# Weight conversion from fp32 to bf16 and its writeback: all in the first tile, or spread over the first four

### What does this kernel compute?

```python
for l in range(2):                                   # DEPTH
    h = rms_norm(x, norm1_g[l])
    z = einsum('bsd,de->bse', h, w_in[l])            # 1024 -> 3584
    lru_x, lru_gate, sc_b, sc_c, sc_x = split(z)
    lru_x = causal_dwconv(lru_x, lru_conv_w[l]) + lru_conv_b[l]
    y_lru = rg_lru(lru_x, ...) * gelu(lru_gate)      # gates, then a scan over positions
    y_sc = sc_b * causal_dwconv(sc_c * sc_x, sc_conv_w[l])
    x = x + einsum('bse,ed->bsd', concat(y_lru, y_sc), w_out[l])   # 1536 -> 1024
    h = rms_norm(x, norm2_g[l])
    u = causal_dwconv(einsum('bsd,df->bsf', h, w_up[l]), ffn_conv_w[l])  # 1024 -> 6144
    gate, up = split(u)
    x = x + einsum('bsf,fd->bsd', gelu(gate) * up, w_down[l])      # 3072 -> 1024
return rms_norm(x, final_g)
```

### Which lines change?

A chunk i is now read in fp32 and cast ("direct") in tile t as long as t <= i mod 4, and written back in tile t = i mod 4 alone. So the first tile casts all 232 chunks and writes back a quarter of them; the second casts three quarters and writes back another quarter; the third casts half, the fourth a quarter, and from the fifth on all loads are bf16. A chunk that is not direct in a tile is loaded in bf16 as before. The lookahead of casts and of staging loads is the same, now counted in direct chunks.

```diff
--- before.py
+++ after.py
@@ -396,15 +396,26 @@
         T0N = len(worder) // len(tiles)
         NSTG = 4
         CA = 2
+        WBK = 4
         STG = sb("STG", [128, NSTG, 1024], F32)
         for i_ in range(NSTG):
             sc.dma_sem("stg%d" % i_)
         for i_ in range(nslot):
             sc.dma_sem("wb%d" % i_)
-        t0 = {"dma": 0, "cast": 0}
-
-        def t0_dma(c):
-            st = c % NSTG
+
+        def is_direct(i):
+            return (i // T0N) <= ((i % T0N) % WBK)
+
+        def does_wb(i):
+            t = i // T0N
+            return t == ((i % T0N) % WBK) and t < len(tiles) - 1
+
+        DIR = [i for i in range(len(worder)) if is_direct(i)]
+        dpos = {"dma": 0, "cast": 0}
+
+        def d_dma(n):
+            c = DIR[n]
+            st = n % NSTG
             pcs = w_pieces(worder[c])
             ntot = sum(pc[3] for pc in pcs)
             sc.dma("sp", "stg%d" % st,
@@ -412,8 +423,9 @@
                                                  in_=F32T[pc[0]][pc[1]:pc[1] + 128, pc[2]:pc[2] + pc[3]]) for pc in pcs],
                    writes=[("STG", st * 1024, st * 1024 + ntot)])
 
-        def t0_cast(c):
-            st = c % NSTG
+        def d_cast(n):
+            c = DIR[n]
+            st = n % NSTG
             slot = c % nslot
             pcs = w_pieces(worder[c])
             ntot = sum(pc[3] for pc in pcs)
@@ -423,35 +435,32 @@
             else:
                 sc.op("act", lambda a: a.activation(out=WR[:, slot, 0:ntot], in_=STG[:, st, 0:ntot], func=AF.Copy),
                       reads=[("STG", st * 1024, st * 1024 + ntot)], writes=[("WR", slot * 1024, slot * 1024 + ntot)])
-            if len(tiles) > 1:
+            if does_wb(c):
                 sc.dma("sp", "wb%d" % slot,
                        [lambda q, pc=pc: q.dma_start(out=B16T[pc[0]][pc[1]:pc[1] + 128, pc[2]:pc[2] + pc[3]],
                                                      in_=WR[:, slot, pc[4]:pc[4] + pc[3]]) for pc in pcs],
                        reads=[("WR", slot * 1024, slot * 1024 + ntot)],
                        writes=[dreg(pc) for pc in pcs])
 
-        def t0_advance(i):
-            target = min(T0N, i + CA + 1)
-            while t0["cast"] < target:
-                while t0["dma"] <= t0["cast"]:
-                    t0_dma(t0["dma"])
-                    t0["dma"] += 1
-                t0_cast(t0["cast"])
-                t0["cast"] += 1
-                while t0["dma"] < min(T0N, t0["cast"] + NSTG):
-                    t0_dma(t0["dma"])
-                    t0["dma"] += 1
-
-        wstate["issued"] = T0N
+        def d_advance(i):
+            while dpos["cast"] < len(DIR) and DIR[dpos["cast"]] <= i + CA:
+                while dpos["dma"] <= dpos["cast"]:
+                    d_dma(dpos["dma"])
+                    dpos["dma"] += 1
+                d_cast(dpos["cast"])
+                dpos["cast"] += 1
+                while dpos["dma"] < min(len(DIR), dpos["cast"] + NSTG):
+                    d_dma(dpos["dma"])
+                    dpos["dma"] += 1
 
         def wget(key, q=0):
             i = wstate["pos"]
             assert worder[i] == key, (worder[i], key)
             wstate["pos"] += 1
-            if i < T0N:
-                t0_advance(i)
+            d_advance(i)
             while wstate["issued"] < min(len(worder), i - q + nslot):
-                issue_load(wstate["issued"])
+                if not is_direct(wstate["issued"]):
+                    issue_load(wstate["issued"])
                 wstate["issued"] += 1
             return i % nslot
```

### What does the profiler show before the change?

How to read it: one execution, slowest core, us unless ns; L and a number is a source line. 1 busy time by engine, 2 the same in 40 slices (tenths; PEclk the granted TensorE clock), 3 DMA queues, 4 the chain that set the end, 5 groups by cost and what they waited for, 6 DMA issues and landing times.

```text
span 4029.1 us, 56415 instructions; the slowest of 8 cores (3996.5 to 4029.1 us)
## 1 busy us (share of the span) xinstructions
PE 3533.2 (88%) x16776; PEld 1648.2 (41%) x16776; DVE 2524.6 (63%) x3860; ACT 1890.7 (47%) x3034; POOL 1090.9 (27%) x1087
## 2 busy tenths in 40 slices
PE   5767768899989898989898989999899989898988
PEld 2322223444434443435344444444444444443444
DVE  4664575757565656666675757574757565656665
ACT  6425434444454535454454545444445454535353
POOL 2221222323131313232323232222223131313232
PEclk9898899999999999999999999999999999999999
DMA  7899896554545453645354545454555445453544
GB/s 227 282 314 297 262 314 206 157 158 139 151 138 174 128 157 108 205 121 164 119 169 138 164 123 172 147 158 133 157 158 147 142 148 172 129 155 121 177 130 139
DMA packets 376558, 684.53 MB, mean 170 GB/s; under 512 B 40016, under 2 KB 113872, under 8 KB 376272
## 3 DMA queue, kind: packets, MB, share of 16 engines
q1 hardware_dynamic: 375984, 679.88, 55.1%
q0 software_dynamic: 288, 1.05, 0.2%
HBM read 606.32 MB, written 75.50 MB: 169 GB/s over the span
## 4 chain that ended last, share of the span: by engine, by line
PE 59%; DVE 13%; ACT 12%; DMA 10%; issue 4%; POOL 1%; SPq 1%; DVEq 0%; ACTq 0%; POOLq 0%
PE PS L511 38%; PE PS L666 15%; PE PS L692 4%; DMA STG<-wup_t 4%; DVE HS L643 3%; DMA STG<-wdn_t 2%; DVE H L499 2%; PE PS L481 2%; ACT A L570 2%; DVE T L540 1%; ACT TH L567 1%; DVE Y L650 1%; DMA WR<-wout_b 1%; DMA STG<-wout_t 1%; ACT M L625 1%
## 5 line engine op out<-in xcount | busy, mean ns | idle before, releaser
L511 PE MATMUL PS<-H,WR 128*128 128x458 bf16 (+4 forms) x10944 | 2329.4, 369 | 207.0 <-DVE H L499 97.6
L511 PEld LDWEIGHTS PS<-H,WR 128*128 128x128 bf16 x10944 | 1083.7, 100 | 1425.2 <-issue 278.4
L723 POOL TENSOR_TENSOR ACTB<-GE,U 128x456 bf16<-128x456 f32 (+1 forms) x432 | 514.3, 1191 | 1037.7 <-DVE U L717 854.4
L666 PE MATMUL PS<-ACTB,WR 128*128 128x456 bf16 (+1 forms) x3456 | 676.0, 356 | 39.4 <-DVE WR L421 39.4
L717 DVE SCALAR_TENSOR_TENSOR G<-PS,V,G 128x456 f32<-128x456 f32 (+1 forms) x864 | 596.6, 690 | 91.4 <-ACT G L713 31.1
L717 DVE SCALAR_TENSOR_TENSOR U<-PS,V,U 128x456 f32<-128x456 f32 (+1 forms) x864 | 596.4, 690 | 79.3 <-ACT U L713 26.0
L478 ACT ACTIVATE SQ<-X 128x456 bf16<-128x456 f32 (+1 forms) x360 | 190.2, 575 | 642.3 <-DVE X L698 350.2
L666 PEld LDWEIGHTS PS<-ACTB,WR 128*128 128x128 bf16 x3456 | 335.6, 98 | 377.3 <-issue 56.8
L692 PE MATMUL PS<-Y,WR 128*128 128x456 bf16 (+1 forms) x1728 | 380.8, 375 | 104.1 <-DVE Y L650 51.6
L713 ACT ACTIVATE U<-PS,V 128x456 f32<-128x456 f32 (+1 forms) x432 | 275.6, 638 | 320.8 <-PE PS L511 317.2
L670 DVE TENSOR_TENSOR X<-PS,X 128x456 f32<-128x456 f32 (+1 forms) x144 | 90.9, 631 | 489.8 <-PE PS L666 489.8
(11 more groups left out here) (59 smaller groups left out, 1885.6 us busy)
## 6 DMA issues: line engine op xcount, KB each, us to landing
WR<-wup_b SPq DMA_DIRECT2D x768, 256.0 KB, 3.0
WR<-win_b SPq DMA_DIRECT2D x448, 256.0 KB, 2.8
WR<-wdn_b SPq DMA_DIRECT2D x256, 256.0 KB, 2.9
STG<-wup_t SPq DMA_DIRECT2D x96, 512.0 KB, 7.9
WR<-wout_b SPq DMA_DIRECT2D x128, 256.0 KB, 2.6
WR<-wdn_b SPq DMA_DIRECT2D x256, 128.0 KB, 2.2
STG<-win_t SPq DMA_DIRECT2D x56, 512.0 KB, 7.0
wup_b<-WR SPq DMA_DIRECT2D x96, 256.0 KB, 6.7
```

The lines of the kernel that those rows point to most:

```text
L511: mms.append((lambda pe, k=k: pe.matmul(PS[b][:, 0:n], lhsT=wap(slot, k), rhs=H[:, k, c0:c0 + n], start=(k == 0), stop=(k == KD - 1)), [rW ...
L666: mms.append((lambda pe, slot=slot, kk=kk, k=k: pe.matmul(PS[b][:, 0:w], lhsT=wap(slot, kk), rhs=SRC[:, k, 0:w], start=(k == 0), stop=(k = ...
L723: sc.op("pool", lambda g: g.tensor_tensor(out=ACTB[:, j, 0:w], in0=GE[:, r, 0:w], in1=U[:, r, 0:w], op=ALU.mult), reads=[r3("GE", WM, r, 0 ...
```

### What were the times without the change?

| | before |
|---|---|
| time, median of 2 runs | 4034.73 us |
| the profiled execution: its time, its span | 4030.15 us, 4029.1 us |
| PE, DVE, ACT, POOL busy | 88%, 63%, 47%, 27% of the span |
| moved by DMA | 684.53 MB: HBM read 606.32 MB, written 75.50 MB |
| staging loads (fp32) of "up", 512 KB each | x96, 7.9 us from issue to landing |
| loads of bf16 "up" chunks, 256 KB each | x768, 3.0 us |
| writebacks of "up" chunks, 256 KB each | x96, 6.7 us |

### What happened to the run time?

Change in run time: +3.2%.

The changed kernel is slower: the ratio of its time to that of the kernel before is 1.0322, with a 95% interval of 1.0301 to 1.0342, so some 130 us on 4030; the times that it rests on are 4153.59 to 4164.24 us. In the profiled execution, 4253.31 us with a span of 4252.2 us on its slowest core, cores 0 to 3 ran at a lower granted clock (0.91) than cores 4 to 7 (0.94), so rows of after are read from core 5 (span 4142.8 us; in the profile of before the same core has 4002.1 us).

The account below looks back on a forecast made before the run. DMA was taken to bound the first tile and PE the later ones. About 100 us less in the first tile against 80 to 100 more from casts on DVE and ACT gave 4018 us, between 3960 and 4070.

Parts of the forecast that it names:

- an even sum: Whole kernel: 100 us less in the first tile against 80 to 100 more in the next three; within 2% 0.82.
- The forecast of 15 us less: Whole kernel: about 15 us faster, nearly even, at 4018 us; faster by over 2% 0.11.
- ACT gets 132 more casts ... I put a third of these 128 us on the path, 40 us.: Casts on ACT, about 0.97 us each, in stages where it is only partly busy: 40 us more.
- The FFN loses its waits for DMA, about 17, after which DVE binds it.: First tile's FFN: with fewer writebacks, waits for staging loads go, about 17 us less per layer; then DVE binds.
- With 1.5, 1 and 0.5 casts of 0.8 us: FFN steps after the first tile: DVE takes 3.96, 3.56 and 3.16 us against PE's 3.15; 60 us more at most.
- casts near 0.7 us: Later FFNs' DVE casts, if they run nearer 0.7 us than 0.8: 40 us more instead of 60.
- A down projection ... 17 us less, the output projection about 15.: First tile, each layer: a quarter of the writes takes the down projection from 61 to about 44 us, output projection 15 less.
- The writebacks that came back later: Tiles after the first: the postponed writebacks fit in, since those tiles have DMA to spare.
- The other side, 4178 us with all casts on the path,: Alternative: all ACT casts and 144 extra DVE casts of the FFNs on the path, 243 us more against 100 less.

### Why was the prediction wrong?

The prediction was an even sum, 100 us less in the first tile against 80 to 100 more in the next three. Measured, the first tile gave 46 us (it ends at 587 us instead of 633 on the same core) and the next three lost 187, in all 141 on that core. The forecast of 15 us less was missed by some 156: 54 in the first tile, 63 by the casts on ACT, 16 to 36 in the later FFNs and 8 in the later down projections. The main cause of the slowdown is the place of the casts on ACT in that engine's stream: with casts of the "in" and "out" weights in tiles 1 to 3, the six mixers there take 113 us more, and with those weights converted in the first tile alone, as before the change, they take 364 us against 367 before, and the kernel 4081.78 us in its profiled execution (4113.71 in another), beside 4153.59 to 4164.24 with the whole change.

- **"ACT gets 132 more casts ... I put a third of these 128 us on the path, 40 us."** This is the step that failed most. It priced a cast by its length, 0.97 us. What counts is where it stands. A cast is emitted two chunks ahead of its matmuls, so in ACT's stream it comes after the activations of the steps before, and PE can run no more than two chunks past ACT. The mixer before the change lived on PE running far ahead: in tile 3 its eight gate projections ran in one piece of 12.6 us beside ACT's square root, where PE now waited 6.28 us in the middle of them for one cast of 1.05 us. PE's wait for casts was 15.6, 16.4 and 15.2 us in a mixer with 21, 14 and 7 casts: one cast in four chunks pins PE as well as three. With the same casts five chunks ahead the six mixers took 421 us instead of 480, and with the same casts made into a scratch tile that no matmul reads 390, against 367 before. So some 23 us are what the casts cost by being made, and up to 90 hang on PE waiting for their place; 59 of these came back by the lookahead alone. The output projections took 10 us less after the longer mixers, which leaves 103 us net where 40 were forecast.
- **A part of the mixers' loss is the clock.** While PE waited in pieces, the granted clock of tile 1's first mixer was 0.81, a mean of stretches at 1.2 and 2.4 GHz (in tile 3 it was 0.50 for 5.5 us after the wait of 6.28 us), against 0.92 before, and a projection's matmul took 415 ns against 381. PE's busy time in that mixer rose from 54.5 to 63.8 us, beside the 15.6 us of waiting.
- **"The FFN loses its waits for DMA, about 17, after which DVE binds it."** The bound was named rightly, and its size was wrong: the waits went, but each FFN gained 3 us, not 17. The casts took 1.12 us instead of the 0.80 that they took before: a step of the FFN on DVE is 2.76 + 2 x 1.12 = 5.0 us, times 24 the 120 us measured. The wait for DMA had hidden another one. In a step the second cast is held up until GpSimd's multiply is done, so that the two casts take 2.24 us; before the change the second cast often came late, but mostly within that time, and 13 of 21 pairs in the first FFN took 2.24 us there too (within 0.01), the others up to 3.03, and what they took above 2.24 adds up to 3 us. Without that multiply the cast took 0.69 us and the FFN 104. The Trainium skill, page "SBUF — State Buffer", section "SBUF: two separate sides", says that VectorE in a two-port mode and GpSimd take a shared port pair as an exclusive lock for a whole instruction, so that the other blocks. The trace agrees that one held up the other: a cast took 0.68 us or up to 1.65, and the multiply 1.53 beside casts, 1.15 without; that the cast ran in such a mode no row shows.
- **"With 1.5, 1 and 0.5 casts of 0.8 us"**, 40 to 60 us more in the FFNs of tiles 1 to 3: 76 were measured, 34 of them the same contention, which vanished with the multiply. The rest, 42, is what the forecast had for casts near 0.7 us, 40.
- **"A down projection ... 17 us less, the output projection about 15."** The down projections gave 29 us of 34, at 307 GB/s. The output projections gave 7 of 30: the window of 43 us from which they were sized began 6 us before the stage's first matmul, and by first matmuls the stage had taken 35 us on that core. The sum was too high as well: three quarters of its 3.1 MB of writebacks are worth 7 us at 325 GB/s, not 15.
- **The writebacks that came back later** did fit in, as forecast: the down projections of tiles 1 to 3 lost 8 us in all.
- **The other side, 4178 us with all casts on the path,** came near the 4160 measured, but not by its mechanism: mixers with 7 casts, 7.3 us of work, lost 15 to 16 us each, and the two FFNs of tile 3, with 24 casts, lost 4 us together.

What stays open: whether the 54 us that the mixers still lose with casts five chunks ahead would go with a longer lookahead. That was not tried; the ring of 13 slots, of which the output projection holds eight at once, sets a limit of five for this order of the program. Nor was it tried to keep one cast to a step in the FFNs alone.

### What carries over to other kernels?

Work moved onto an engine that is "only partly busy" is priced by its place in that engine's stream, not only by its length: ask what stands ahead of it there, and how far the consumer ran ahead before. A producer that costs the same wait with a third of the instances is a sign of order, and more lookahead, or a scratch destination that nobody reads, tests it. And a wait that is to be removed may have another one behind it: what it gives back is the time to the next thing that holds the engine up (here 3 us of the 17 counted on), so ask what the instruction would have met had it come on time.

### What did the hardware show that had not been expected?

A cast of 128 x 1024 on DVE and a multiply of 128 x 456 on GpSimd do not share the time, one holds up the other. A step of the first tile's FFN in the timeline of core 5 (rows of DVE, GpSimd and PE), changed kernel:

```profile
194.46 2.24 DVE L433 CAST WR<-STG 128x1024 bf16<-128x1024 f32 x2
194.62 1.53 POOL L732 TENSOR_TENSOR ACTB<-GE,U 128x456 bf16<-128x456 f32 x1 [3.28 <-DVE U L726]
195.28 3.29 PE L520 MATMUL PS<-H,WR 128*128 128x458 bf16 x16 [1.53 <-DVE WR L433]
196.61 1.41 DVE L726 SCALAR_TENSOR_TENSOR G<-PS,V,G 128x456 f32<-128x456 f32 x2
197.94 1.41 DVE L726 SCALAR_TENSOR_TENSOR U<-PS,V,U 128x456 f32<-128x456 f32 x2
```

The first cast begins, the multiply comes 0.16 us later and stretches by 0.38 us, as its 1.15 us became 1.53, and the second cast is held until the multiply is done: two casts take 2.24 us where 1.28 us were measured without the multiply. A step of the same FFN in the kernel before:

```profile
203.28 0.68 DVE L421 CAST WR<-STG 128x1024 bf16<-128x1024 f32 x1
203.44 1.53 POOL L723 TENSOR_TENSOR ACTB<-GE,U 128x456 bf16<-128x456 f32 x1 [3.29 <-DVE U L717]
...
204.82 0.69 DVE L421 CAST WR<-STG 128x1024 bf16<-128x1024 f32 x1 [0.86 <-DMA STG<-wup_t]
```

Here the second cast waits 0.86 us for its load, and the pair takes 2.23 us from start to end all the same. In no step of that FFN did a second cast beside the multiply end sooner than 0.54 us after the multiply.

A cast that stands alone in its step is not held up, only the multiply is: in tile 3 of the changed kernel, with at most one cast in a step, no cast of the first FFN took over 0.69 us. With the casts three chunks further ahead the same became true of tile 2 (683 ns a cast, FFNs of 94 and 84 us, as long as an FFN without casts). The convolution operations on DVE, which read PSUM, kept their 0.69 us, also in steps of tile 2 without a cast, where they ran beside a multiply of 1.15 us.
